# Low halves of the operand sums made in pairs, and modulation sums moved to the last down projection, in an eight-core encoder block

## The chip, the cores and the metric

The kernel runs on the 8 cores of one Trainium2 chip. Each core computes its own 128 of the 1024 positions and, for those, the 512 positions before them that its attention reads; the cores exchange nothing. The metric is the device time in microseconds of the slowest core. Times are medians of several executions; the traces show one profiled execution of each kernel.

## The reference, cut to what matters

One layer, all in float32, model width 1024, hidden width 2816:

```python
mod = (silu(c) @ w_ada + b_ada).reshape(B, 3, 3, 1024)   # shift, scale, gate for 3 sub-layers
h = rms_norm(x, g0) * (1 + scale0) + shift0
x = x + 0.5 * (1 + gate0) * (silu(h @ Wg) * (h @ Wu)) @ W_down      # macaron FFN 1
h = rms_norm(x, g1) * (1 + scale1) + shift1
q, k, v, xc, B, C = split(h @ w_in)
A = chunked_attention(norm(q), norm(k), v, rel_bias)     # own chunk of 64 and 8 before it
Bc = B * causal_dwconv3(C * xc)
x = x + (1 + gate1) * concat(rms_norm(A), rms_norm(Bc)) @ w_out
h = rms_norm(x, g2) * (1 + scale2) + shift2
x = x + 0.5 * (1 + gate2) * (silu(h @ Wg2) * (h @ Wu2)) @ W_down2   # macaron FFN 2
x = rms_norm(x, g_final)
```

The change lies in the first FFN and in the sums that make `mod`.

## The kernel before, in words

**Products.** Every large matmul is made of three: an operand is split into a high half (a copy rounded to a shorter type, made by ScalarE, `split_hi`, line 653) and a low half (what the rounding left, made by VectorE, `split_lo`, line 978), and TensorE multiplies high by high, high by low and low by high (`product`, line 1442). The three matmuls have 320 moving columns, half of the 640 positions.

**First FFN.** The 22 tiles of 128 hidden units go through in five parts (`PARTS`, 4, 5, 4, 5, 4 tiles). In each part TensorE runs one *unit* for every hidden tile (gate and up projection, transposed, so that hidden units lie on partitions) and then a *down projection* of the part: eight output tiles m = 0 to 7, each the sum over the part's hidden tiles, which VectorE scales by the gate and adds to the residual `x` (line 1168). Units 0 to 3 are plain: four weight blocks of 512 columns, 96 matmuls each. From unit 4 on a unit has seven blocks of 12 matmuls, Strassen's scheme with seven products: the left operands are b11, t2, t3, t1, b21, t4, b22 (`PRODUCTS`), where t1 to t4 are sums of quarters of the input h (`window_sums`), and some weight blocks are sums made by GpSimd (`weight_sums`, line 580). The partial results are put together by VectorE (`combine`, line 1102) with the names u, ub and sil in the trace; the sixth block of a unit may only start when the second combination, `ub`, is done. The product of SiLU(gate) and up is written into `sil` (line 1109 in plain units, 1139 in the others), ScalarE makes its high half, and GpSimd (line 593), or VectorE for the last unit of a part (line 1158), its low half `hid_lo`.

**Operand sums.** GpSimd makes the first half of t1 to t4 (line 564), VectorE the second half after unit 1 (line 1149), ScalarE their four high halves after unit 2 (line 793), and VectorE their four low halves, each 128x1280 and written over the sum itself, in the order t2, t3, t1, t4 (line 1153) right behind its work of unit 2. TensorE needs them first in unit 4, t4 as its sixth block.

**Part 0's down projection.** TensorE runs hidden tiles 0 to 2 of m = 0 and 1, waits for `hid_done` (the `sil` of unit 3), runs hidden tiles 0 to 2 of m = 2, waits for `hid_ready` (`hid_lo` of unit 3), runs the last hidden tile of m = 0, 1 and 2, and then m = 3 to 7 whole. From m = 4 on it waits for the residual of m - 4. Unit 4 waits for six residuals.

**Modulation sums.** A row of 128 outputs of `mod` is one VectorE instruction over 1024 columns (`ada_sum`, line 987, destination `ada_ring` in the trace) on a 512 KB piece of `w_ada`. There are 72 of them; the first 16 run before the first unit. The other 56 are laid out by `ADA_AT`: a dictionary from a block's number n to a sum's number, in order. VectorE runs the sum after its work for block n (`later_ada`). ScalarE's queue issues the load of the sum after that one when it comes by block n (`next_ada`, `load_ada`, line 732); the ring has two slots, so a load waits for the sum two before it. The order of the sums is: gates of the first sub-layer, one for every m of a down projection, then shift, scale and gate of the other two.

**Order.** Each engine's order is written out by hand. VectorE's after block n of a unit: combination or product, low halves of the weight blocks that n frees (`FREED`), the modulation sum of n. In a down projection, for each m: residual, low half of the weights, modulation sum. SyncE's queue loads the weights, 512 KB each, as their ring slots come free; before the loads of the later stages it waits for the last modulation sum, since the rows loaded there lie over the ring.

Of the kernel before, what the change touches and what calls it, by code (L numbers as in the profile page):

```python
# [5 lines left out]
F32 = mybir.dt.float32  # L6
F32R = mybir.dt.float32r
ALU = mybir.AluOpType
# [8 lines left out]
KD = D // P  # L17
# [31 lines left out]
OPW = KH * HALF  # L49
# [3 lines left out]
PARTS = (4, 5, 4, 5, 4)  # L53
# [9 lines left out]
UNIT, DOWN = [], []  # L63
# [84 lines left out]
ADA_START = 2 * KD  # L148


ADA_AT = [UNIT[2] + 2, UNIT[2] + 3] + [UNIT[3] + i for i in (0, 1, 2)]
for p in range(NP):
    for G in range(max(PLAIN, PART0[p]), PART0[p] + PARTS[p]):
        ADA_AT.append(UNIT[G] + 1)
    if p < NP - 1:
        ADA_AT += range(DOWN[p], DOWN[p] + KD * PARTS[p] // 4 - (PARTS[p] - 3))
    else:
        ADA_AT += range(DOWN[p], DOWN[p] + KD, 2)
LATE_ADA = {UNIT[G] + 1 for G in range(PLAIN, KF)}
ADA_AT = dict(zip(ADA_AT, range(ADA_START, len(ADA))))  # L160
assert len(ADA_AT) == len(ADA) - ADA_START
ADA_RING, ADA_SLOTS = 2, 6
# [9 lines left out]
def build(nc, xw, w_ada, small, rows, weights, bias_rows, mask, out):  # L172
# [12 lines left out]
    op_hi = at("op_hi", len(OPERANDS) * OPW, F32R, R_H)  # L185
    op_lo = at("op_lo", len(OPERANDS) * OPW, F32R, R_H + 35 * KB)
    op_f = at("op_f", len(OPERANDS) * OPW, F32, R_H + 35 * KB)
# [106 lines left out]
    with ctx:  # L294
# [22 lines left out]
        t_pool, t_dve, t_hi_done, t_ready = (sem(n) for n in ("t_pool", "t_dve", "t_hi_done", "t_ready"))  # L317
# [118 lines left out]
        def op(t, name, k, w=HALF):  # L436

            a = OPERANDS.index(name) * OPW + k * HALF
            return t[:, a:a + w]
# [520 lines left out]
        def _(dve):  # L960
# [30 lines left out]
            def later_ada(n):  # L991

                if n in ADA_AT:
                    ada_sum(ADA_AT[n])

            def sum_bases():

                for sub in range(3):
                    a, b = (SM_BADA + mod_col(sub, part, 0) for part in (SCALE, GATE))
                    g = SM_GN + sub * KD  # L1000
                    link(nc.vector.scalar_tensor_tensor(sm[:, a:a + KD], sm[:, a:a + KD], 1.0, sm[:, g:g + KD],
                                                        ALU.add, ALU.mult))
                    link(nc.vector.tensor_scalar(sm[:, b:b + KD], sm[:, b:b + KD], 1.0, 1.0 if sub == 1 else 0.5,
                                                 ALU.add, ALU.mult))
# [88 lines left out]
            for p in range(NP):  # L1093
                for g in range(PARTS[p]):
# [53 lines left out]
                                    dve.wait_ge(t_dve, 4 * (i - KH // 2) + j)  # L1148
                                nc.vector.tensor_tensor(dst, a, c, ALU.subtract).then_inc(t_dve, 1)
                    if G == 2:  # L1150
                        for i, name in enumerate(("t2", "t3", "t1", "t4")):
                            dve.wait_ge(t_hi_done, i + 1)
                            nc.vector.tensor_tensor(op(op_lo, name, 0, OPW), op(op_f, name, 0, OPW),  # L1153
                                                    op(op_hi, name, 0, OPW).bitcast(F32), ALU.subtract).then_inc(t_ready, 1)

                dve.wait_ge(hid_ready, G)
                dve.wait_ge(hid_hi_done, G + 1)
# [3 lines left out]
                    later_ada(UNIT[PART0[p] + PARTS[p] - 1] + 1)  # L1161
                if p == NP - 1:
                    break
                for m in range(KD):
                    dve.wait_ge(chunk_done, down_tile_at(p, m, PARTS[p] - 1)[0] + 1)
                    dve.wait_ge(*mod_of(0, GATE, m))
                    xm = halves(xk(m))
                    nc.vector.scalar_tensor_tensor(xm, both(down_pair(p, m)), mcol(0, GATE, m), xm, ALU.mult, ALU.add)\
                        .then_inc(x_done, 1)
                    for n in down_blocks(p, m):  # L1170
                        for q in FREED[n]:
                            split_lo(q)
                        later_ada(n)

            def last_residual(e, m):

# [770 lines left out]
```

## Time and profile before

| | |
|---|---|
| median of the runs (2 runs) | 719.98 us (719.27 to 720.68) |
| the profiled execution's own time | 720.29 us |
| its span, slowest core (the eight: 713.7 to 718.3) | 718.3 us |
| TensorE matmul busy | 672.5 us, 94% |
| TensorE weight loads busy | 626.8 us, 87% |
| VectorE busy | 589.9 us, 82% |
| ScalarE busy | 332.1 us, 46% |
| GpSimd busy | 259.3 us, 36% |
| read from HBM | 131.45 MB, 184 GB/s over the span |

Times in rows are microseconds from the start of the slowest core's span. A line of the order of time gives start, length, engine, line of the kernel, operation, what is written from what, shape, and in brackets how long the engine had been idle before it and what ended the wait. The busy time of an engine in a stretch is not its peak: matmuls overlap, so each shows 0.31 us though a new one starts every 0.15 us. PE is TensorE, DVE VectorE, ACT ScalarE, POOL GpSimd, SP SyncE; ACTq is ScalarE's queue issuing a DMA. The stages are: start and first modulation sums to about 60 us, first FFN to about 470, projections and attention to about 600, second FFN and output to the end.

### The profile page before, as it was taken

The numbers are of one execution on the slowest core, as the hardware profiler recorded it, in microseconds if no ns is written. First come the engines' busy times: TensorE is split into PE (matmuls) and PEld (weight loads), VectorE is DVE, ScalarE is ACT, GpSimd is POOL, SyncE is SP. The second block draws the span as 40 slices with busy tenths as digits, with TensorE's granted clock in tenths as the row PEclk, the third lists the DMA queues.
The fourth block names the chain that finished last, engine by engine and source line by source line (L and its number), as shares of the span: only waits on it lengthen the run. The fifth ranks groups of instructions, "written<-read, shape, count | busy, mean of one in ns | idle before, by whom it ended". The sixth has DMA issues, their size and how long they took to land.

```text
span 718.3 us, 10688 instructions; the slowest of 8 cores (713.7 to 718.3 us)
## 1 busy us (share of the span) xinstructions
PE 672.5 (94%) x4086; PEld 626.8 (87%) x4086; DVE 589.9 (82%) x771; ACT 332.1 (46%) x527; POOL 259.3 (36%) x161
## 2 busy tenths in 40 slices
PE   2599989899999999999999999999999998999995
PEld 1489989899999999999999999998888777787873
DVE  3898989699878998799968897668526698999986
ACT  4436512344322453144521354254625555988772
POOL 0005434363414624356233451242006643043333
PEclk9999999999999999999999999999999999999999
DMA  8986636433635264623644345419733649999980
GB/s 250 310 244 173 185 100 178 135 128 101 252 123 172 95 220 154 206 89 93 224 154 147 121 173 184 140 36 289 234 134 90 184 136 311 341 323 325 342 292 29
DMA packets 37345, 133.18 MB, mean 185 GB/s; under 512 B 4369, under 2 KB 4881, under 8 KB 37168
## 3 DMA queue, kind: packets, MB, share of 16 engines
q1 hardware_dynamic: 28944, 102.63, 44.2%
q10 hardware_dynamic: 8064, 29.36, 13.0%
q8 instruction: 32, 0.52, 0.3%
q0 software_dynamic: 288, 0.52, 0.3%
q14 instruction: 17, 0.14, 0.1%
HBM read 131.45 MB, written 0.52 MB: 184 GB/s over the span
## 4 chain that ended last, share of the span: by engine, by line
PE 73%; DVE 15%; issue 4%; DMA 3%; ACT 2%; SPq 1%; POOL 1%; ACTq 0%; POOLq 0%; DVEq 0%
PE pair L1442 69%; DVE w_lo L978 7%; DMA raw<-weights 3%; DVE ada L987 1%; DVE op_lo L1153 1%; PE pair L1736 1%; DVE ada_ring L987 1%; PE pair L1704 1%; ACT w_hi L653 1%; DVE h_f L1027 1%; DMA ada_ring<-w_ada 1%; PE pair L1729 1%; SPq L497 1%; POOL w_lo L550 0%; DVE op_lo L1034 0%
## 5 line engine op out<-in xcount | busy, mean ns | idle before, releaser
L978 DVE TENSOR_TENSOR w_lo<-raw,w_hi 128x512 fp32r<-128x512 f32 (+1 forms) x200 | 238.3, 1208 | 47.8 <-ACT w_hi L653 47.1
L653 ACT CAST w_hi<-raw 128x512 fp32r<-128x512 f32 (+1 forms) x212 | 170.9, 818 | 153.9 <-PE pair L1442 113.6
L1442 PE MATMUL pair<-op_hi,w_hi 128*128 128x320 f32 x600 | 187.9, 313 | 11.7 <-DVE op_lo L1034 3.5
L1442 PE MATMUL pair<-op_lo,w_hi 128*128 128x320 f32 x600 | 186.5, 311 | 0.0
L1442 PE MATMUL pair<-op_hi,w_lo 128*128 128x320 f32 x600 | 186.5, 311 | 0.0
L1442 PEld LDWEIGHTS pair<-op_hi,w_hi 128*128 128x128 f32 x600 | 113.5, 189 | 15.3 <-DVE b_lo L1034 5.3
L1442 PEld LDWEIGHTS pair<-op_lo,w_hi 128*128 128x128 f32 x600 | 113.6, 189 | 0.0
L1442 PEld LDWEIGHTS pair<-op_hi,w_lo 128*128 128x128 f32 x600 | 113.6, 189 | 0.0
L1442 PE MATMUL pair<-hid_hi,w_hi 128*128 128x320 f32 (+2 forms) x352 | 109.8, 312 | 2.7 <-DVE sil L1109 2.4
L1442 PE MATMUL pair<-hid_hi,w_lo 128*128 128x320 f32 (+2 forms) x352 | 109.5, 311 | 0.0
L1442 PE MATMUL pair<-hid_lo,w_hi 128*128 128x320 f32 (+2 forms) x352 | 109.4, 311 | 0.0
L580 POOL TENSOR_TENSOR wsum<-raw 128x512 f32<-128x512 f32 x36 | 63.1, 1754 | 108.0 <-DVE w_lo L978 95.6
L987 DVE CUSTOM_DVE_ANT_0 ada_ring<-ada_ring,s_row,sm 128x1024 f32<-128x1024 f32 x62 | 84.6, 1365 | 13.3 <-DMA ada_ring<-w_ada 12.0
L653 ACT CAST w_hi<-wsum 128x512 fp32r<-128x512 f32 x72 | 44.5, 621 | 97.2 <-PE pair L1442 82.3
L1442 PE MATMUL pair<-w_hi,h_hi 128*128 128x512 f32 x216 | 85.9, 398 | 1.2 <-DVE w_lo L978 0.7
L1442 PE MATMUL pair<-w_hi,h_lo 128*128 128x512 f32 x216 | 84.3, 390 | 0.0
L1442 PE MATMUL pair<-w_lo,h_hi 128*128 128x512 f32 x216 | 84.1, 389 | 0.0
L978 DVE TENSOR_TENSOR w_lo<-wsum,w_hi 128x512 fp32r<-128x512 f32 x72 | 75.0, 1049 | 0.1
L1442 PEld LDWEIGHTS pair<-hid_hi,w_hi 128*128 128x128 f32 x352 | 66.8, 190 | 3.2 <-DVE sil L1109 2.6
L1442 PEld LDWEIGHTS pair<-hid_lo,w_hi 128*128 128x128 f32 x352 | 66.7, 190 | 0.0
L1442 PEld LDWEIGHTS pair<-hid_hi,w_lo 128*128 128x128 f32 x352 | 66.7, 190 | 0.0
L593 POOL TENSOR_TENSOR hid_lo<-sil,hid_hi 128x640 fp32r<-128x640 f32 x17 | 31.7, 1868 | 83.8 <-ACT hid_hi L756 83.8
(185 smaller groups left out, 896.9 us busy)
## 6 DMA issues: line engine op xcount, KB each, us to landing
raw<-weights SPq DMA_DIRECT2D x164, 512.0 KB, 6.9
ada_ring<-w_ada ACTq DMA_DIRECT2D x56, 512.0 KB, 4.4
ada<-w_ada SPq DMA_DIRECT2D x10, 512.0 KB, 7.8
ada_ring<-w_ada SPq DMA_DIRECT2D x6, 512.0 KB, 13.1
bias<-bias_rows SPq DMA_DIRECT2D x8, 320.0 KB, 8.4
x<-xw SPq DMA_DIRECT2D x3, 640.0 KB, 7.7
row<-rows SPq DMA_DIRECT2D x1, 1536.0 KB, 17.4
x<-xw SPq DMA_DIRECT2D x2, 320.0 KB, 10.6
```

Of the source, the lines that this page charges most:

```text
L497: sp.dma_start(w, w_ada[ADA[t]]).then_inc(loaded_sem, 16)
L580: nc.gpsimd.tensor_tensor(dst, x0, x1, f).then_inc(wsum_done, 1)
L593: nc.gpsimd.tensor_tensor(hid_lo[g][:], sil[G % 2][:], hid_hi[g][:].bitcast(F32), ALU.subtract).then_inc(hid_ready, 1)
L653: nc.scalar.copy(block_part(w_hi, n, 0, width(n)), source(n)).then_inc(hi_done, 1)
L978: nc.vector.tensor_tensor(lo, source(n), hi.bitcast(F32), ALU.subtract).then_inc(lo_dve, 1)
L987: nc.vector.tensor_tensor_reduce(out=w, in0=w, in1=s_row[:], scale=factor, scalar=sm[:, SM_BADA + f:SM_BADA + f + 1], op0=ALU.mult, op1=AL ...
L1027: nc.vector.scalar_tensor_tensor(h_f[:, k * T:(k + 1) * T], xk(k), mcol(0, SCALE, k), r, ALU.mult, ALU.mult)\
L1153: nc.vector.tensor_tensor(op(op_lo, name, 0, OPW), op(op_f, name, 0, OPW), op(op_hi, name, 0, OPW).bitcast(F32), ALU.subtract).then_inc(t_ ...
L1442: mm = nc.tensor.matmul(dst, a, b, start=first and i == 0, stop=read_between or (last and i == 2), skip_group_check=read_between)
L1704: return nc.tensor.matmul(pair[score_pair(h)][:, e * BANK:e * BANK + HALF], q_t[r, h // 2 * P:(h // 2 + 1) * P], k_sb[r, a:a + HALF], star ...
L1729: mm = nc.tensor.transpose(pair[P_PAIR][:, t * P:(t + 1) * P], s_buf[h % 2][:, t * P:(t + 1) * P], ident[:])
L1736: mm = nc.tensor.matmul(bank[Y_BANK][:, h * HD:(h + 1) * HD], p_t[h % 2][:, t * P:(t + 1) * P], v_sb[:, t * DA + h * HD:t * DA + (h + 1) * ...
```

## The change

The low halves of t2 and t3 stay where all four were, after unit 2. That of t1 is made after VectorE's `hid_lo` of unit 3, ahead of the down projection of part 0, and that of t4 inside that down projection, after the work of m = 2. The places of the modulation sums change: unit 3 has one instead of three, the last down projection has m = 0, 1, 2, 4, 6 instead of 0, 2, 4 (the fourth entry there, m = 6, had no sum left). Every sum in between sits at the place where the one two after it was. The new `max(1, ...)` gives the same number as before for parts of 4 and 5 tiles.

```diff
-ADA_AT = [UNIT[2] + 2, UNIT[2] + 3] + [UNIT[3] + i for i in (0, 1, 2)]
+ADA_AT = [UNIT[2] + 2, UNIT[2] + 3, UNIT[3]]
 for p in range(NP):
     for G in range(max(PLAIN, PART0[p]), PART0[p] + PARTS[p]):
         ADA_AT.append(UNIT[G] + 1)
     if p < NP - 1:
-        ADA_AT += range(DOWN[p], DOWN[p] + KD * PARTS[p] // 4 - (PARTS[p] - 3))
+        ADA_AT += range(DOWN[p], DOWN[p] + KD * PARTS[p] // 4 - max(1, PARTS[p] - 3))
     else:
-        ADA_AT += range(DOWN[p], DOWN[p] + KD, 2)
+        ADA_AT += [DOWN[p] + m for m in (0, 1, 2, 4, 6)]
...
+            def low_t(i):
+
+                name = ("t2", "t3", "t1", "t4")[i]
+                dve.wait_ge(t_hi_done, i + 1)
+                nc.vector.tensor_tensor(op(op_lo, name, 0, OPW), op(op_f, name, 0, OPW), op(op_hi, name, 0, OPW).bitcast(F32),
+                                        ALU.subtract).then_inc(t_ready, 1)
...
                     if G == 2:
-                        for i, name in enumerate(("t2", "t3", "t1", "t4")):
-                            dve.wait_ge(t_hi_done, i + 1)
-                            nc.vector.tensor_tensor(op(op_lo, name, 0, OPW), op(op_f, name, 0, OPW),
-                                                    op(op_hi, name, 0, OPW).bitcast(F32), ALU.subtract).then_inc(t_ready, 1)
+                        low_t(0)
+                        low_t(1)
...
                 if p == NP - 1:
                     break
+                if p == 0:
+                    low_t(2)
                 for m in range(KD):
...
                         for q in FREED[n]:
                             split_lo(q)
                         later_ada(n)
+                    if p == 0 and m == 2:
+                        low_t(3)
```

## Rows read from the trace of the kernel before

**Rows 1.** Chain that ended last, shares of the span by engine, from the page.

```profile
PE 73%; DVE 15%; issue 4%; DMA 3%; ACT 2%; SPq 1%; POOL 1%; ACTq 0%; POOLq 0%; DVEq 0%
```

**Rows 2.** Windows: stretch, length, busy us of each engine (instructions), granted clock, DMA share, GB/s.

```profile
78.00:162.00 84.00, 79.02 (x524) 77.99 (x522) 75.12 (x92) 29.23 (x47) 37.83 (x21) 0.98 0.48 143
162.00:470.00 308.00, 307.81 (x2087) 307.56 (x2085) 262.76 (x352) 114.80 (x205) 121.94 (x73) 1.00 0.46 154
...
100.00:104.00 4.00, 3.23 (x13) 3.23 (x14) 2.45 (x3) 1.25 (x2) 0.00 (x0) 0.65 0.96 270
136.00:140.00 4.00, 3.04 (x21) 3.08 (x22) 4.00 (x6) 0.62 (x1) 3.33 (x3) 1.00 0.00 0
```

**Rows 3.** TensorE's matmuls in order of time, from the down projection of part 0.

```profile
92.95 0.31 PE L1442 MATMUL pair<-hid_hi,w_hi 128*128 128x320 f32 x1
...
98.08 0.31 PE L1442 MATMUL pair<-hid_hi,w_lo 128*128 128x320 f32 x1
100.77 0.42 PE L1442 MATMUL pair<-hid_hi,w_hi 128*128 128x320 f32 x1 [2.38 <-DVE sil L1109]
...
101.93 0.47 PE L1442 MATMUL pair<-hid_hi,w_lo 128*128 128x320 f32 x1
...
105.56 0.41 PE L1442 MATMUL pair<-hid_hi,w_hi 128*128 128x320 f32 x1 [0.34 <-DVE hid_lo L1158]
...
136.96 0.39 PE L1442 MATMUL pair<-op_hi,w_hi 128*128 128x320 f32 x1 [2.10 <-issue]
...
162.45 0.41 PE L1442 MATMUL pair<-op_hi,w_hi 128*128 128x320 f32 x1 [0.19 <-DVE ub L1102]
```

**Rows 4.** VectorE in order of time, from the four low halves to residual m = 0.

```profile
85.54 9.72 DVE L1153 TENSOR_TENSOR op_lo<-op_f,op_hi 128x1280 fp32r<-128x1280 f32 x4 [0.58 <-ACT op_hi L793]
95.18 1.78 DVE L978 TENSOR_TENSOR w_lo<-raw,w_hi 128x512 fp32r<-128x512 f32 x1
...
99.90 0.81 DVE L1109 TENSOR_TENSOR sil<-pair,sil 128x640 f32<-128x640 f32 x1
...
102.87 1.29 DVE L987 CUSTOM_DVE_ANT_0 ada_ring<-ada_ring,s_row,sm 128x1024 f32<-128x1024 f32 x1 [1.55 <-DMA ada_ring<-w_ada]
...
106.74 0.89 DVE L1168 SCALAR_TENSOR_TENSOR x<-pair,mod,x 128x640 f32<-128x640 f32 x1 [1.23 <-PE pair L1442]
```

**Rows 5.** Line 1153 alone (ns min/median/max), and a 1024-column low half of weights.

```profile
L1153 DVE TENSOR_TENSOR op_lo<-op_f,op_hi x4: 2199/2584/2585, 85.5 to 92.7; 128x1280 fp32r<-128x1280 f32 x4
...
477.81 1.22 DVE L978 TENSOR_TENSOR w_lo<-raw,w_hi 128x1024 fp32r<-128x1024 f32 x1
```

**Rows 6.** ScalarE's SiLU of unit 3; GpSimd's first weight sum of unit 5.

```profile
88.89 0.70 ACT L765 ACTIVATE sil<-pair 128x640 f32<-128x640 f32 x1
...
110.99 2.19 POOL L580 TENSOR_TENSOR wsum<-raw 128x512 f32<-128x512 f32 x1 [14.57 <-DVE w_lo L978]
```

**Rows 7.** VectorE in part 0's down projection: residual m = 6, sum behind it.

```profile
124.31 0.88 DVE L1168 SCALAR_TENSOR_TENSOR x<-pair,mod,x 128x640 f32<-128x640 f32 x1
...
131.18 1.29 DVE L987 CUSTOM_DVE_ANT_0 ada_ring<-ada_ring,s_row,sm 128x1024 f32<-128x1024 f32 x1 [5.40 <-DMA ada_ring<-w_ada]
```

**Rows 8.** Modulation loads, us to landing: all; those issued near 121.5, 460.5 and 446.

```profile
ada_ring<-w_ada ACTq DMA_DIRECT2D x56, 512.0 KB, 4.4
...
ada_ring<-w_ada ACTq DMA_DIRECT2D x1, 512.0 KB, 9.6
...
ada_ring<-w_ada ACTq DMA_DIRECT2D x1, 512.0 KB, 3.2
...
ada_ring<-w_ada ACTq DMA_DIRECT2D x1, 512.0 KB, 5.5
```

**Rows 9.** Last down projection: sum of m = 0, residuals from m = 7, TensorE's statistics.

```profile
458.66 1.28 DVE L987 CUSTOM_DVE_ANT_0 ada_ring<-ada_ring,s_row,sm 128x1024 f32<-128x1024 f32 x1
...
469.59 1.40 DVE L1183 SCALAR_TENSOR_TENSOR x<-pair,mod,x 128x384 f32<-128x384 f32 x3 [1.46 <-PE pair L1442]
...
470.26 0.83 PE L1465 MATMUL pair<-ones,acc 128*128 128x1 f32 x6
```

## The prediction

> **What bounds the kernel now.** I read the chain of waits first: three quarters of the span is TensorE [rows 1]. The windows say where TensorE is not the chain: between 162 and 470 us it is busy 307.81 of 308 us, between 78 and 162 only 79.02 of 84 [rows 2]. So only what happens before 162 us, or a new wait after it, can move the end; a shift at 162 is handed on whole, because everything up to 470 is matmul behind matmul.
>
> Then TensorE's own order of time [rows 3]. A down tile's matmuls follow each other at (98.08 - 92.95)/35 = 0.1466 us. After the 36th (m = 0 and 1, three of four hidden tiles) it waits 2.38 us for the product `sil` of unit 3, runs the 18 of m = 2 slowly (0.47 us in the row against 0.31; the window's granted clock is 0.65 [rows 2], so part of it is at 1.2 GHz instead of 2.4), and waits again, 0.34 us for `hid_lo`, until 105.56. Those 18 took 105.22 - 100.77 = 4.45 us instead of 2.64: 1.8 lost to the clock. Unhindered, the 54 matmuls from 92.95 would end at 92.95 + 54 x 0.1466 = 100.87. **This place costs 4.69 us.** Unit 4 then lacks its second combination: its sixth block starts at 136.96 after 2.10 us. From 98.23 to 162.45, where the sixth block of unit 6 starts [rows 3], stand 156 + 168 + 60 = 384 matmuls, 56.3 us at full pitch; TensorE took 64.2. **7.9 us is all that is to be had here.**
>
> Why is `sil` late? VectorE's order [rows 4]: from 85.54 to 95.26 it makes all four low halves, then a weight low half (1.78), a modulation sum, another weight half and another sum, and only at 99.90 `sil`. After it comes a third sum, which waits for its load until 102.87, and `hid_lo` behind that. All of that queue is what the change edits.
>
> **The change, part by part.** Low halves: two remain ahead of unit 3. Of the four, the first took 2.20, the others up to 2.58 [rows 5], 9.72 together; two away frees about 4.9 us. Sums: unit 3 loses two of its three (the second and third). With one low half and one weight half each as in the rows, VectorE is at `sil` about 85.54 + 4.7 + 1.7 (weight half) + 1.2 (sum) + 1.4 (weight half) = 94.5. ScalarE has its SiLU from 88.89 [rows 6], and the last matmul of unit 3 ends at 92.95, so neither holds it. TensorE asks for `sil` at 98.23: the first stall goes, with 3 us to spare. `hid_lo`, behind `sil` (0.8) and two weight halves (about 2.4), takes 0.8 itself and is there near 98.5, needed at 100.87. Third low half right behind it: ends near 101, before the first residual is due at 105.56 - 4.69 + 0.88 = 101.75. It costs nothing; its cover is VectorE's wait for the first down tile, and without that it would cost its 1.5 to 2.6.
>
> So the residual of m = 0 moves from 106.74 to 102.05, 4.7 earlier. From there VectorE, not TensorE, sets the pace: six steps took 124.31 - 106.74 = 17.57, 2.93 each [rows 4, 7], against 24 x 0.1466 = 3.52 a tile on TensorE that has three tiles' start. **The fourth low half lies in this queue** (after m = 2), on the path. No row has it without GpSimd at work. From below: 1.22 us for 1024 columns [rows 5] makes 1.5 for 1280. From above: 2.58. GpSimd starts its sums one step after m = 0 [rows 6] and is in them when this one runs, so I take 1.9, between the ends. The residuals from m = 3 on are then 4.7 - 1.9 = 2.8 earlier. TensorE starts unit 4 at 100.87 + 138 x 0.1466 = 121.1 and wants six residuals; the sixth ends near 102.05 + 5 x 2.93 + 1.9 + 0.9 = 119.5. No wait, but only 1.6 to spare.
>
> The Trainium skill (SBUF — State Buffer, "Who interferes with whom") says that a VectorE `tensor_tensor` with both inputs in SBUF shuts GpSimd's reads out, and is shut out by them, for a whole instruction. By that rule the fourth half would wait out a GpSimd sum and cost the upper end, 2.6, and the forecast be 0.7 later. The trace agrees in kind: the weight half at 95.18 took 1.78 us for 512 columns with GpSimd at work (it was until 110.99 - 14.57 = 96.4), one of 1024 columns without it 1.22.
>
> **What is late next.** After m = 6 VectorE waits 5.40 us for the load of its next sum [rows 7]. That load took 9.6 us (issued near 131.18 - 9.6 = 121.6), where a lone one takes 3.2 [rows 8]; two weight loads and another modulation load were under way. Its issue is tied by the two-slot ring to the sum two before it, and the two weight loads to VectorE's low half of the last block of unit 4, at m = 4. All of them are on VectorE's own clock, so this wait moves along with it rather than shrinking; only the sum's number changes (two lower). VectorE then runs on without a gap, and TensorE waits for its `ub` at the sixth block of units 4, 5 and 6. That chain keeps its 2.8: unit 4's sixth block starts near 136.96 - 2.8 = 134.2. TensorE, now earlier, gets there at 100.87 + 198 x 0.1466 = 129.9. **Its wait grows from 2.1 to 4.3 us**: most of the 4.7 is given back here.
>
> A clock cost comes with it. After the 2.38 us wait TensorE lost 1.8 us to the lower clock; after the 2.10 us wait the clock stayed full [rows 2, 3]. With 4.3 us I expect the fall. Between the sixth blocks of units 4 and 6 stand 168 matmuls, 24.6 us, and they took 162.45 - 136.96 = 25.5, because VectorE was the slower; that 0.9 is room in which TensorE can lag unseen. So 1.8 - 0.9 = 0.9 shows at 162 us (bounds 0 and 1.8). Gain at 162: 2.8 - 0.9 = 1.9.
>
> **The moved sums.** The list of places has as many loads and sums as before (56), each sum now runs where the one two after it ran. Two are new in the last down projection: it has sums at m = 0, 1, 2, 4, 6 where it had 0, 2, 4. The `max(1, ...)` alters no value for parts of 4 and 5 tiles. VectorE has 2 x 1.28 us more work there, in its waits for TensorE, but with two slots a load can start only after the sum two before it. The sum at m = 2 needs a load issued at the end of the sum of m = 0, 458.66 + 1.28 = 459.95; the one at m = 6 needs a load issued after the sum of m = 2 and the residual behind it. With latency t, residual m = 7 starts at 459.95 + t + 1.2 + 0.6 + t + 1.2 = 462.95 + 2t, where it started at 469.59 [rows 9], right ahead of TensorE's statistics at 470.26. With the lone load's t = 3.2 nothing is late, with 4.4, the median of all these loads [rows 8], 2.2. No weight load is under way, so I stay nearer the lone one: t = 3.7, **0.7 late**. The two added loads stand in ScalarE's queue ahead of its squares of m = 1 and 2, and their waits are for sums that end before those squares can start. SyncE's queue waits for the last sum ahead of the row load, but first for the end of the whole down projection, which is later, so that costs nothing; GpSimd's queue holds only squares there and shifts along.
>
> **Sum.** 2.8 - 0.9 - 0.7 = 1.2 off the profiled execution's 720.29, so 719.1. That execution stands 0.3 above the median of the runs, 719.98, hence **718.8**. Its own range, with 1.5 to 2.6 for the fourth half, 0 to 0.9 for the clock and 0 to 2.2 for the last down: 716.8 to 721.0.
>
> **Rivals.**
> *The load is not late (0.2).* For: 9.6 us is far above the median of 4.4 and the 3.2 of a lone load [rows 8]. Against: the two weight loads that share the engines come at the same step. If it landed within 4 us, the chain would gain another 5.4, TensorE's own pace would bind, and 7.9 - 0.7 = 7.2 would be won: 712.8; with half of it, and no fall of the clock, 2.8 + 2.7 - 0.7 = 4.8: 715.2. The Trainium skill (DMA: Bandwidth & Descriptors, "Anatomy of one DMA — SWDGE (gpsimd) path") fits a lone DMA as about 2.0 us plus bytes over 436e3, an estimate of 3.2 us here. The lone load agrees, the crowded one does not.
>
> *The last down projection becomes the stall (0.13), the case of the other side.* Place: the sums at m = 2 and m = 6, TensorE's statistics behind them. Price: 2t - 6.64. At the 5.5 us of the load at 446 us [rows 8] this is 4.4, so 4.4 - 1.9 = 2.5 worse than now: 722.5. It decides the sign from 2t - 6.64 = 1.9, t = 4.3 us. Against it: no weight load is under way there, and the three loads of that stretch came without a wait.
>
> *The stall at unit 3 stays (0.07).* If `sil` were held by something that the sum does not have (a weight half that waits for ScalarE), the change would not do what it says and the time would be 720 to 720.5. VectorE was never idle there, which speaks against it.
>
> **How the numbers follow.** Forecast 0.6, load in time 0.2, late last sums 0.13, no effect 0.07. The range leaves out the far half of the second and most of the third: 714.3 to 721.5. Two per cent, about what a measurement of this kernel can tell from no change, is 14.4 us; no case reaches it. Faster 0.01, within 0.98, slower 0.01.
>
> **What would show it.** Right: no wait of TensorE near 98 and granted clock 1.00 there; residual m = 0 at 102; a wait of 4 us at unit 4's sixth block, with the modulation load of m = 6 at 8 us or more; that block of unit 6 near 160.5; statistics of the last down about 0.7 us behind their matmuls. Wrong: the wait at unit 4 under 2 us (first rival), or TensorE idle over 2 us near 470 (second).

## The result and the profile after

Over 16 runs of the changed kernel and 15 of the kernel before, the medians are 721.98 and 720.29 us; the ratio is **1.0027, 95% interval [1.0019, 1.0035]**, some 1.9 us slower (1.7 by the two medians). The forecast was 1.2 us faster; 721.98 lies above its range of 714.3 to 721.5. The profiled execution took 721.96 us. Its slowest core is core 1, where core 0 was in the rows of before; the cores of one execution differ by 4.4 to 4.6 us, so absolute times are compared only with the other cores in view. In some executions one die shows a lower clock and takes some per cent longer; medians and ratios below leave these out.

The chain of the changed kernel by engine (shares as in [rows 1]):

```profile
PE 80%; DVE 11%; issue 3%; DMA 2%; ACT 2%; POOL 1%; SPq 0%; ACTq 0%; POOLq 0%; DVEq 0%
```

VectorE lost four points and TensorE won seven (core 1 against core 0 of before), which fits the shorter waits at the start. The windows of core 1 (columns as in [rows 2]):

```profile
78.00:162.00 84.00, 80.44 (x538) 80.20 (x537) 75.03 (x92) 30.82 (x50) 40.75 (x23) 0.98 0.45 127
162.00:470.00 308.00, 304.61 (x2064) 304.14 (x2062) 263.34 (x353) 114.49 (x206) 119.69 (x71) 1.00 0.54 157
100.00:104.00 4.00, 4.00 (x29) 4.00 (x28) 3.29 (x5) 1.38 (x3) 0.00 (x0) 1.00 0.39 131
130.00:140.00 10.00, 7.60 (x41) 7.63 (x42) 9.63 (x13) 2.14 (x5) 6.15 (x4) 0.83 0.39 135
470.00:475.00 5.00, 4.89 (x29) 4.92 (x30) 0.64 (x2) 1.40 (x3) 2.32 (x3) 0.66 0.00 0
```

Between 78 and 162 us TensorE has 14 matmuls more than core 0 of before, at 100 us it is busy throughout at full clock. But the long stretch is no longer solid: 304.61 of 308 us instead of 307.81, and right behind it the clock stands at 0.66. VectorE at the first down projection, in order of time:

```profile
97.25 1.48 DVE L1000 TENSOR_TENSOR op_lo<-op_f,op_hi 128x1280 fp32r<-128x1280 f32 x1
100.72 0.88 DVE L1175 SCALAR_TENSOR_TENSOR x<-pair,mod,x 128x640 f32<-128x640 f32 x1 [1.98 <-PE pair L1451]
...
108.58 1.36 DVE L987 CUSTOM_DVE_ANT_0 ada_ring<-ada_ring,s_row,sm 128x1024 f32<-128x1024 f32 x1 [0.87 <-DMA ada_ring<-w_ada]
...
109.87 2.58 DVE L1000 TENSOR_TENSOR op_lo<-op_f,op_hi 128x1280 fp32r<-128x1280 f32 x1
...
120.46 0.87 DVE L1175 SCALAR_TENSOR_TENSOR x<-pair,mod,x 128x640 f32<-128x640 f32 x1
...
126.62 1.28 DVE L987 CUSTOM_DVE_ANT_0 ada_ring<-ada_ring,s_row,sm 128x1024 f32<-128x1024 f32 x1 [4.69 <-DMA ada_ring<-w_ada]
```

The third low half (97.25) lies in a wait that is left over even so, 1.98 us. The fourth (109.87) takes 2.58 on every core. GpSimd is at work then, until 111.09:

```profile
107.30 1.56 POOL L580 TENSOR_TENSOR wsum<-wsum,raw 128x512 f32<-128x512 f32 x1
108.81 2.28 POOL L580 TENSOR_TENSOR wsum<-raw 128x512 f32<-128x512 f32 x1
```

The load behind m = 6 is late as in [rows 7]. Between 78 and 475 us TensorE of core 1 has three waits of over 0.3 us, these two and 0.92 us for `hid_lo` at 277.64:

```profile
132.40 0.38 PE L1451 MATMUL pair<-op_hi,w_hi 128*128 128x320 f32 x1 [3.56 <-issue]
...
470.11 0.80 PE L1474 MATMUL pair<-ones,acc 128*128 128x1 f32 x6 [2.58 <-POOL acc L538]
```

**The second is the loss.** In [rows 9] these column sums follow the matmuls without a wait. How the last down projection runs now, VectorE, ScalarE and GpSimd together:

```profile
455.40 0.62 DVE L1192 SCALAR_TENSOR_TENSOR x<-pair,mod,x 128x384 f32<-128x384 f32 x1 [2.51 <-PE pair L1451]
...
461.12 1.28 DVE L987 CUSTOM_DVE_ANT_0 ada_ring<-ada_ring,s_row,sm 128x1024 f32<-128x1024 f32 x1 [1.64 <-DMA ada_ring<-w_ada]
...
463.58 2.97 POOL L538 TENSOR_TENSOR acc<-acc,sq 128x384 f32<-128x384 f32 x2 [2.45 <-ACT sq L667]
463.77 1.90 DVE L987 CUSTOM_DVE_ANT_0 ada_ring<-ada_ring,s_row,sm 128x1024 f32<-128x1024 f32 x1 [0.31 <-DMA ada_ring<-w_ada]
...
465.61 1.13 DVE L1192 SCALAR_TENSOR_TENSOR x<-pair,mod,x 128x384 f32<-128x384 f32 x2
466.25 1.05 ACT L667 ACTIVATE sq<-x 128x384 f32<-128x384 f32 x2 [2.22 <-DVE x L1192]
466.68 1.28 DVE L987 CUSTOM_DVE_ANT_0 ada_ring<-ada_ring,s_row,sm 128x1024 f32<-128x1024 f32 x1
466.85 3.12 POOL L538 TENSOR_TENSOR acc<-acc,sq 128x384 f32<-128x384 f32 x2 [0.30 <-ACT sq L667]
467.90 1.39 DVE L1192 SCALAR_TENSOR_TENSOR x<-pair,mod,x 128x384 f32<-128x384 f32 x3
```

The residuals of m = 5 and m = 6 come together at 465.61, behind the sum of m = 4. ScalarE squares them from 466.25, GpSimd adds them one after the other, 3.12 us for two, until 466.85 + 3.12 = 469.97. The column sums start at 470.11. The last residual itself, m = 7, had been there since 468.5; TensorE reads its square directly, so it is not among GpSimd's six additions (m = 1 to 6). On all eight cores the column sums start 0.14 to 0.15 us behind the last of these additions, and 0.5 to 1.6 us behind the last residual.

The additions did not only come late, one of the last two also took longer. In the kernel before, with no sum at m = 6, they take 1.01 us each; core 0:

```profile
468.76 1.01 POOL L538 TENSOR_TENSOR acc<-acc,sq 128x384 f32<-128x384 f32 x1 [0.28 <-ACT sq L667]
```

In the changed kernel one of the two takes 1.8 to 2.0 us on every core, the one that runs while VectorE is in the sum of m = 6. It goes the other way too: on core 1 the sum of m = 4 (463.77) took 1.90 us, where the others in the rows took 1.28. In medians over the cores, counted from residual m = 0, the fifth addition starts 1.9 us later than before, the last two take 0.7 longer, and 0.35 us of that was slack: 2.3.

What core 1 shows holds for all eight. The table gives medians over the eight cores of each kernel's profiled execution (starts of instructions; "to sums" is from residual m = 0 of the last down projection to the column sums of the first stretch, "to next" from those to the column sums of the second; waits are TensorE's, the runs are medians). Below the first two rows stand the experiments of the next section. They ran on three chips, each with the kernel before beside it, so kernels of different groups are compared by their ratio. In b2 and f1 "to sums" holds three and fifteen more products.

| kernel | residual m = 0, first down | wait, unit 4 | residual m = 0, second down | residual m = 0, last down | to sums | to next | runs: median, ratio to before |
|---|---|---|---|---|---|---|---|
| before | 105.7 | 0.9 | 197.8 | 456.7 | 12.14 | 13.42 | 720.29 |
| changed | 100.9 | 3.4 | 195.6 | 454.5 | 14.42 | 14.93 | 721.98, 1.0027 |
| a1 | 101.3 | 2.8 | 195.9 | 454.4 | 12.14 | 13.42 | 718.31, 0.9967 |
| a2 | 103.3 | 1.0 | 194.9 | 453.6 | 14.63 | 16.48 | 722.26, 1.0030 |
| a3 | 100.8 | 2.7 | 195.0 | 456.5 | 12.14 | 13.42 | 722.61, 1.0036 |
| b1 | 101.0 | 2.8 | 195.5 | 454.1 | 12.85 | 13.43 | 719.52, 0.9990 |
| b4 | 100.6 | 2.9 | 194.7 | 453.9 | 13.03 | 13.40 | 719.43, 0.9997 |
| b2 | 100.9 | 2.8 | 194.4 | 453.1 | 14.49 | 16.84 | 722.77, 1.0047 |
| f1 | 101.0 | 3.0 | 195.8 | 454.6 | 14.52 | 17.10 | 724.63, 1.0070 |
| d1 | 100.8 | 2.9 | 195.8 | 454.4 | 12.46 | 13.40 | 719.39, 0.9999 |
| d2 | 101.6 | 0 | 191.3 | 449.9 | 12.47 | 13.39 | 713.96, 0.9921 |
| e1 | 105.2 | 0 | 194.9 | 454.3 | 12.45 | 13.40 | 718.78, 0.9981 |
| e2 | 101.4 | 0 | 191.1 | 449.8 | 12.42 | 13.39 | 713.38, 0.9910 |
| e3 | 102.8 | 0 | 191.1 | 449.9 | 12.47 | 13.40 | 713.00, 0.9901 |

Read down the first two rows: 4.8 us ahead at the first residual, 2.2 at the second down projection and still 2.2 at the last. Then 14.42 - 12.14 = 2.3 us go at the column sums, and 14.93 - 13.42 = 1.5 in the stretch behind them.

The 1.5 is the clock. One core escaped it, and that makes the cleanest comparison. The same window on cores 4 and 3 of the changed kernel:

```profile
470.00:475.00 5.00, 4.91 (x42) 4.93 (x43) 1.65 (x4) 2.27 (x5) 2.82 (x4) 1.00 0.00 0
```

```profile
470.00:475.00 5.00, 5.00 (x24) 5.00 (x25) 1.62 (x4) 0.84 (x2) 1.72 (x3) 0.50 0.00 0
```

Core 4 waited 2.22 us and went on at 2.4 GHz: 42 matmuls, and "to next" is 13.39 us there. Cores 0 and 3, whose waits of 2.18 and 2.19 us were no longer, did not escape. Core 3, at 1.2 GHz all through, did 24. Five cores needed 14.9 us, cores 3 and 6 16.5: a fall costs 1.5 or 3.1 us here. Busy time does not tell the two apart, the number of matmuls and the granted clock do.

### The profile page after: what moved, and what is told of

Its sections match the earlier page's. It is cut to its first block, busy times and chain, and to the rows that moved or that the text cites. A ratio compares the mean times of both kernels' runs of the same rounds, so it can differ in the third digit from the quotient of the medians.

```text
span 720.0 us, 10688 instructions; the slowest of 8 cores (715.6 to 720.0 us)
## 1 busy us (share of the span) xinstructions
PE 674.5 (94%) x4086; PEld 630.7 (88%) x4086; DVE 590.9 (82%) x771; ACT 332.8 (46%) x527; POOL 259.2 (36%) x161
## 4 chain that ended last, share of the span: by engine, by line
PE 80%; DVE 11%; issue 3%; DMA 2%; ACT 2%; POOL 1%; SPq 0%; ACTq 0%; POOLq 0%; DVEq 0%
PE pair L1451 76%; DVE w_lo L978 3%; DVE ada L987 2%; DMA x<-xw 1%; DVE ada_ring L987 1%; PE pair L1745 1%; DVE h_f L1034 1%; ACT w_hi L653 1%; PE pair L1713 1%; DMA ada_ring<-w_ada 1%; PE pair L1738 1%; DVE op_lo L1041 1%; PE pair L1823 1%; DVE acc L1017 0%; POOL w_lo L550 0%
## 5 line engine op out<-in xcount | busy, mean ns | idle before, releaser
L1451 PE MATMUL pair<-op_hi,w_hi 128*128 128x320 f32 x600 | 188.0, 313 | 12.2 <-issue 3.6
L987 DVE CUSTOM_DVE_ANT_0 ada_ring<-ada_ring,s_row,sm 128x1024 f32<-128x1024 f32 x62 | 88.4, 1425 | 12.2 <-DMA ada_ring<-w_ada 10.8
L978 DVE TENSOR_TENSOR w_lo<-wsum,w_hi 128x512 fp32r<-128x512 f32 x72 | 72.6, 1016 | 0.7 <-ACT w_hi L653 0.7
```

The source lines that it names most:

```text
L978: nc.vector.tensor_tensor(lo, source(n), hi.bitcast(F32), ALU.subtract).then_inc(lo_dve, 1)
L987: nc.vector.tensor_tensor_reduce(out=w, in0=w, in1=s_row[:], scale=factor, scalar=sm[:, SM_BADA + f:SM_BADA + f + 1], op0=ALU.mult, op1=AL ...
L1451: mm = nc.tensor.matmul(dst, a, b, start=first and i == 0, stop=read_between or (last and i == 2), skip_group_check=read_between)
```

## The experiments

### Which half of the change costs (a1, a2)

a1 keeps the low halves in pairs and puts the sums back:

```diff
-ADA_AT = [UNIT[2] + 2, UNIT[2] + 3, UNIT[3]]
+ADA_AT = [UNIT[2] + 2, UNIT[2] + 3] + [UNIT[3] + i for i in (0, 1, 2)]
...
-        ADA_AT += [DOWN[p] + m for m in (0, 1, 2, 4, 6)]
+        ADA_AT += range(DOWN[p], DOWN[p] + KD, 2)
```

> The low halves in pairs as in the changed kernel, the modulation sums back at their old places (two more at unit 3, three instead of five in the last down projection). Theory A (the two sums added to the last down projection cost about 4 us there, everything before it gained): TensorE meets the column sums of the first stretch without a wait, as before, and the kernel takes 717 to 718.5 us, 0.995 to 0.998 of the kernel before. Theory B (the third and fourth low half beside the first down projection and the wait that they make at unit 4 cost what the earlier residuals gain): 720 to 722 us, as the changed kernel.

Measured: 718.31 us, 0.9967 [0.9958, 0.9976]. The column sums follow without a wait on every core:

```profile
467.28 0.28 PE L1451 MATMUL pair<-hid_hi,w_lo 128*128 128x256 f32 x1
467.56 0.83 PE L1474 MATMUL pair<-ones,acc 128*128 128x1 f32 x6
```

a2 is the kernel before with the list of places of the changed one.

> The three sums moved as in the changed kernel, the four low halves left together after the third unit. Theory A: the wait of 2.2 to 2.6 us at the column sums and the slower clock after it are there in full, with about half of the gain at the first down projection: 721.5 to 723.5 us. Theory B: it gains what two sums of VectorE are worth in front of the first down projection and loses nothing: 717 to 719 us.

Measured: 722.26 us, 1.0030 [1.0020, 1.0040], "to sums" 14.63, "to next" 16.48. Theory A holds in both. The low halves in pairs gain 0.3% by themselves, the moved sums lose 0.3% by themselves; put together they lose 0.3%, not nothing. The sums do gain at the start (first residual at 103.3, from 105.7), but what is gained there is gained by the low halves too, and the loss at the end comes in full: TensorE waits 2.2 to 2.9 us at the column sums.

### Other places for the two sums (a3)

```diff
-        ADA_AT += range(DOWN[p], DOWN[p] + KD * PARTS[p] // 4 - max(1, PARTS[p] - 3))
+        ADA_AT += range(DOWN[p], DOWN[p] + KD * PARTS[p] // 4 - 1)
...
-        ADA_AT += [DOWN[p] + m for m in (0, 1, 2, 4, 6)]
+        ADA_AT += [DOWN[p] + m for m in (0, 2, 4)]
```

> The changed kernel, but the two sums that it adds to the last down projection stand at the last-but-one block of the second and of the fourth down projection, which held none. Theory A: the last down projection is that of the kernel before, all that was gained up to it stays: 716.5 to 718.5 us, 3 to 5 us under the changed kernel. Theory B: within 0.7 us of the changed kernel, 721 to 722.5 us. If the two blocks had no room either, a wait of TensorE at the end of these down projections shows it.

Measured: 722.61 us, 1.0036 [1.0022, 1.0050]. I had written 716.5 to 718.5: **a miss**. The last down projection is that of before (12.14, 13.42), so that part of the theory stands, but the two blocks were not free. Core 0, VectorE and then TensorE behind the second down projection:

```profile
229.28 1.35 DVE L987 CUSTOM_DVE_ANT_0 ada_ring<-ada_ring,s_row,sm 128x1024 f32<-128x1024 f32 x1 [1.51 <-DMA ada_ring<-w_ada]
```

```profile
234.28 0.42 PE L1451 MATMUL pair<-op_hi,w_hi 128*128 128x320 f32 x1 [1.89 <-DVE ub L1109]
```

The added sum waits 1.51 us for its load and takes 1.35 itself; VectorE is then 2.9 us late in a unit that it runs through without a gap, and TensorE waits 1.89 us for `ub`. The fourth down projection shows the same; from the second to the last, the kernel takes 261.5 us instead of 258.9. A block without a sum is no idle time: the place was empty because the unit behind it has none to give.

### Residual, load or addition (b1, b4)

b1 leaves out 376 of the 384 columns of GpSimd's additions in the first stretch:

```diff
-                nc.gpsimd.tensor_tensor(acc[:, SCOLS[e]], acc[:, SCOLS[e]], sq[k % 2][:, SCOLS[e]], ALU.add)\
+                cols = SCOLS[e] if e else slice(0, 8)
+                nc.gpsimd.tensor_tensor(acc[:, cols], acc[:, cols], sq[k % 2][:, cols], ALU.add)\
```

> The changed kernel with GpSimd's six additions of squares of the first stretch cut from 384 columns to 8, so that the statistics lack the rest. Theory A1 (the wait at the column sums is the serial chain residual, square, addition at 1.45 us each, behind residuals that came late): the wait falls from 2.2 to 2.6 us to 0.5 us or less, and the clock does not fall: 718.5 to 720 us. Theory A2 (the wait is for the last residual itself and its square on ScalarE): the wait keeps 1.5 us or more, 721 to 722 us.

Measured: 719.52 us, 0.9990 [0.9976, 1.0005]. The wait was to fall to 0.5 us or less; its median is 0.7. On core 0, with its new releaser:

```profile
469.15 0.83 PE L1475 MATMUL pair<-ones,acc 128*128 128x1 f32 x6 [0.80 <-DVE x L1193]
```

b4 leaves out the last three modulation loads; the sums then read what their slot holds:

```diff
-                    act.dma_start(w, w_ada[ADA[t]]).then_inc(loaded_sem, 16)
+                    if t < 69:
+                        act.dma_start(w, w_ada[ADA[t]]).then_inc(loaded_sem, 16)
...
-                dve.wait_ge(*ready)
+                dve.wait_ge(*(ready if t < 69 else ada_of(t - 2)))
```

> The changed kernel in which the last three modulation sums read what their slot of the ring still holds, their loads left out (so their results are not the reference's). Theory A1 (VectorE's time for the two more sums is the loss, 1.27 us each): the wait at the column sums keeps 1.5 us or more, the time 720.5 to 721.5 us. Theory A2 (the two-slot ring makes the later sums wait 1.0 and 0.6 us for their loads, and these come straight onto the last residuals): the wait falls to under 1 us, 718.5 to 720 us.

Measured: 719.43 us, 0.9997 [0.9985, 1.0010]. On core 0:

```profile
467.97 0.80 PE L1475 MATMUL pair<-ones,acc 128*128 128x1 f32 x6 [0.89 <-DVE x L1193]
```

In b4 the releaser in the row is not what TensorE waited for: the last residual ended at 467.50, and the last addition at 467.82, 0.15 us before the column sums, as in the changed kernel.

```profile
466.03 1.79 POOL L538 TENSOR_TENSOR acc<-acc,sq 128x384 f32<-128x384 f32 x1
```

So of the 2.3 us, the two more sums make 0.9 by their time alone (b4: 13.03 - 12.14), and the late loads the rest. Both work through the additions: with the loads late and the additions short, 0.7 is left (b1: 12.85 - 12.14), though the residual of m = 7 starts as late as in the changed kernel (12.2 us behind residual m = 0 in the median, 12.3 there, 11.5 before). Even in b4 most of the 0.9 is the last addition, 1.79 us beside a sum instead of 1.01. The two prices do not add up to 2.3, since each removal frees the same chain. In both the granted clock between 470 and 475 us is 1.00 on core 0, and "to next" is 13.4: with the wait down to 0.9 us or less the fall of the clock went too, on all cores of b4 and on seven of b1, and the runs are 2.2 to 2.7 us under the changed kernel by the ratios. (A wait of that length is not safe: core 3 of b1 fell behind 0.49 us, and f1 will show more.)

### Hiding the wait behind more products (b2, f1)

Both put the column sums, their spread and what follows on VectorE and ScalarE one (b2) or two (f1) output tiles later; on TensorE f1 has this:

```diff
-                    if e and m == 1:
+                    if e and m == 3:
                         pe.wait_ge(x_done, KD * NP)
                         stretch_stats(0, bank[6])
-                    elif e and m == 3:
+                    elif e and m == 5:
                         spread_rstd(1, *STRETCH[0], bank[2])
```

> The changed kernel with the column sums of the first stretch, their spread and what follows from them one output tile later on each engine, so that 12 more products of 1.7 us in all cover the wait. Theory A: the wait falls from 2.2 to 2.6 us to under 1 us and the clock stays at its upper level: 719.5 to 721 us. Rival (the delay only passes on to the V projection, whose first operands come 1.7 us later): a wait of 1.5 us or more in front of the V projection and 721.5 to 723 us.

Measured: 722.77 us, 1.0047 [1.0032, 1.0063]; the wait is still 1.9 to 2.2 us. The expectation held an error: tile m = 2 of the second stretch has three products left to do there, not twelve, so it covered 0.35 us and decided nothing. f1 was made for that.

> The changed kernel with the column sums of the first stretch two output tiles later. The tile m = 2 of the second stretch has only three products left to do there (0.12 us apart), which is why one tile hardly covered anything; m = 3 has twelve. Fifteen products cover 1.8 us of the wait of 2.2 to 2.6 us. Theory A (wait and the fall of the clock after it are the loss): the wait falls to 0.3 to 0.8 us, the granted clock stays at its upper level on most cores, and the kernel takes 719.5 to 721 us. Rival (the V projection waits in its place for operands that come 1.8 us later): a wait of 1 us or more in front of the V projection, and 721.5 to 723 us.

Measured: 724.63 us, 1.0070 [1.0052, 1.0088]. The rival was right. Core 0:

```profile
469.60 0.80 PE L1477 MATMUL pair<-ones,acc 128*128 128x1 f32 x6 [0.75 <-DVE x L1193]
...
481.39 0.47 PE L1454 MATMUL pair<-w_hi,h_hi 128*128 128x512 f32 x1 [2.62 <-DVE h_lo L1061]
```

The wait at the column sums shrank to 0.4 to 0.75 us, and one of 2.2 to 2.6 opened in front of the V projection on all eight cores. The clock fell even so, on core 0 already behind the 0.75:

```profile
470.00:475.00 5.00, 5.00 (x34) 5.00 (x34) 0.65 (x2) 2.45 (x5) 3.38 (x5) 0.73 0.01 3
```

What hangs on the column sums (power, spread, `h_tmp`, high and low halves) is on the path itself; work put between only moves the wait down.

### How many sums the last down projection takes, and the late load of m = 6 (d1, d2)

d1 has four sums there, m = 0, 2, 4, 6, and one more at unit 3 than the changed kernel. d2, whose edit is shown, has the same four, but all three sums at unit 3, and takes the one away that stood at m = 6 of the first down projection:

```diff
-ADA_AT = [UNIT[2] + 2, UNIT[2] + 3, UNIT[3]]
+ADA_AT = [UNIT[2] + 2, UNIT[2] + 3] + [UNIT[3] + i for i in (0, 1, 2)]
...
-        ADA_AT += range(DOWN[p], DOWN[p] + KD * PARTS[p] // 4 - max(1, PARTS[p] - 3))
+        ADA_AT += range(DOWN[p], DOWN[p] + KD * PARTS[p] // 4 - (2 if p == 0 else PARTS[p] - 3))
...
-        ADA_AT += [DOWN[p] + m for m in (0, 1, 2, 4, 6)]
+        ADA_AT += [DOWN[p] + m for m in (0, 2, 4, 6)]
```

> Low halves in pairs; of the two sums that the first experiment put back, one stays at unit 3 and one goes to the last down projection, which so holds four sums (m = 0, 2, 4, 6) instead of five. Theory A (each sum beyond three delays the residuals by what the last down projection has no slack for): the wait at the column sums is 0 to 1 us, the time 718.5 to 720 us, between the 718.7 with three and the 722 with five sums. Rival (the fifth sum with its load is what counts, the fourth is covered by the 1.5 us that VectorE idles before m = 5 and m = 6 with three sums): no wait, 717.5 to 718.7 us.

> Low halves in pairs, the five early sums at their old places, but the first down projection without the sum at m = 6 (its load came 3.5 us late) and the last with four sums. Theory A (that load sets the last residual, so the first combination of unit 4 and TensorE's wait of 3.2 us at its sixth block): the wait falls under 0.5 us and the kernel takes 715 to 717 us. Rival (low halves of the weights and wsum set the combination): the wait stays over 2 us, 718 to 720 us.

Measured: d1 719.39 us, 0.9999 [0.9988, 1.0009]; d2 **713.96 us, 0.9921 [0.9904, 0.9939]** (three runs, hence the width), faster than the 715 to 717 us expected. The fourth sum costs 12.46 - 12.14 = 0.3 us; the fifth, in the changed kernel, 2.0 and the clock. The 0.3 is the slower addition alone: on six cores of d1 the residual of m = 7 starts no later than before and the last addition starts no later, but takes 1.67 to 1.70 us instead of 1.01 beside the sum of m = 6. On core 1:

```profile
465.54 1.67 POOL L538 TENSOR_TENSOR acc<-acc,sq 128x384 f32<-128x384 f32 x1 [0.28 <-ACT sq L667]
```

Core 2 of d2, VectorE at the end of the first down projection:

```profile
121.98 0.87 DVE L1175 SCALAR_TENSOR_TENSOR x<-pair,mod,x 128x640 f32<-128x640 f32 x1
122.77 0.68 DVE L978 TENSOR_TENSOR w_lo<-wsum,w_hi 128x512 fp32r<-128x512 f32 x1
123.37 0.87 DVE L1175 SCALAR_TENSOR_TENSOR x<-pair,mod,x 128x640 f32<-128x640 f32 x1
...
127.17 0.49 DVE L1109 TENSOR_TENSOR ub<-pair,u 128x320 f32<-128x320 f32 x1 [0.73 <-PE pair L1451]
```

and of d1, where the residual of m = 6 stands at 121.86:

```profile
127.87 1.28 DVE L987 CUSTOM_DVE_ANT_0 ada_ring<-ada_ring,s_row,sm 128x1024 f32<-128x1024 f32 x1 [4.54 <-DMA ada_ring<-w_ada]
...
129.08 0.88 DVE L1175 SCALAR_TENSOR_TENSOR x<-pair,mod,x 128x640 f32<-128x640 f32 x1
```

Without the sum the last residual follows at 123.37 instead of 129.08, and VectorE waits for TensorE at `ub`, not the other way round. TensorE has no wait at unit 4 on any core and reaches the second down projection 4.5 us sooner. The window from 130 to 140 us, of d1 and then of d2:

```profile
130.00:140.00 10.00, 6.36 (x33) 6.39 (x34) 9.62 (x13) 2.53 (x5) 6.15 (x4) 0.83 0.19 57
```

```profile
130.00:140.00 10.00, 10.00 (x70) 10.00 (x69) 8.57 (x13) 5.37 (x10) 5.84 (x4) 1.00 0.55 159
```

33 against 70 matmuls: TensorE's wait of 3.69 us and the fall of its clock went together, 4.5 us at the second down projection and 5.4 in the runs. The profiled executions differ by 0.8 us more in the attention stage, which none of the two edits touches; the last section is about that.

### Whether the low halves matter without that load, and two refinements (e1, e2, e3)

e1 is the kernel before with the two edits of d2 to its list of places (no sum at m = 6 of the first down projection, 0, 2, 4, 6 in the last), its low halves untouched.

> The kernel before, low halves untouched (four together after the third unit), with only the sum at m = 6 of the first down projection moved to m = 6 of the last (its places there 0, 2, 4, 6). If the late load behind that sum was the bound at unit 4, TensorE's wait of 2.1 us at the sixth block goes and the low halves in pairs add their 4 us on top in the earlier kernel without it: here 716 to 718 us. If the late load and the late low halves hide each other (the residuals of the first down projection start at 106 us and VectorE is behind anyway), the wait stays at 1.5 us or more and the time at 719 to 720.5 us.

Measured: 718.78 us, 0.9981 [0.9972, 0.9991]. The wait at unit 4 is gone, as the first theory says, but the time lies between the two expectations: the stalls at unit 3 stay. TensorE of core 0:

```profile
100.90 0.53 PE L1442 MATMUL pair<-hid_hi,w_hi 128*128 128x320 f32 x1 [2.35 <-DVE sil L1109]
105.82 0.42 PE L1442 MATMUL pair<-hid_hi,w_hi 128*128 128x320 f32 x1 [0.48 <-DVE hid_lo L1158]
```

In per cent to before: load alone -0.19, low halves alone -0.33 (a1), both -0.79 (d2). The runs carry the 0.8 us (0.11%) of the last section in some kernels and perhaps not in others, so the traces are the cleaner witness: at the second down projection the three are 2.9, 1.9 and 6.4 us ahead of before. Each stall hides part of the other; only together do they give what they hold.

e2 is d2 with the last sums at m = 0, 1, 3, 5. e3 is d2 with the third and fourth low half both in front of the first residual:

```diff
                 if p == 0:
                     low_t(2)
+                    low_t(3)
...
-                    if p == 0 and m == 2:
-                        low_t(3)
```

> The kernel with low halves in pairs, five early sums and no sum at m = 6 of the first down projection, but the four sums of the last down projection at m = 0, 1, 3, 5 instead of 0, 2, 4, 6, so that none stands in front of the last residual. Theory A (a sum costs only where it delays the last residuals): the wait of 0.5 us at the column sums goes on the cores that have one, 713 to 714.2 us. Rival (a sum at m = 1 makes the next load late and pushes the middle residuals, which the additions of GpSimd follow one by one): the wait grows to 1 us or more, 714.5 to 716 us.

> As the kernel with the block at m = 6 free and the last sums at 0, 2, 4, 6, but with the third and the fourth low half both in front of the first residual of the first down projection, where GpSimd rests. The fourth then takes 1.4 to 1.5 us instead of 2.57 us, and the first residual starts 1.4 to 1.5 us later. If that residual is not what TensorE waits for (it needs the fourth only for m = 4): the same time, 713.5 to 714.7 us. If it is, 714.7 to 716 us with a wait of up to 1.5 us near 103 us.

Measured: e2 **713.38 us, 0.9910 [0.9896, 0.9925]**, e3 713.00 us, 0.9901 [0.9886, 0.9915]. Neither can be told from d2 or from the other; by the ratios all three beat the kernel before by 6 to 7 us and the changed one by 8 to 9. "To sums" is 12.42 in e2 and 12.47 in d2: placing the sums away from the last residual is worth 0.05 us. In e3 the first residual comes 1.2 us later (102.8), with no wait of TensorE for it above 0.3 us. It also shows what made the fourth low half slow: ahead of GpSimd's sums it takes 1.48 us on all eight cores, like the third. Core 0, both in one row:

```profile
100.41 2.88 DVE L1000 TENSOR_TENSOR op_lo<-op_f,op_hi 128x1280 fp32r<-128x1280 f32 x2
```

## Why the prediction was wrong

**What held.** No wait near 98 us, clock 1.00 there. Residual m = 0 is 4.8 us ahead of before in the median, forecast 4.7. (The forecast of 102.05 for its start was for core 0, where it stood at 106.74 before; the median was 105.7, and is 100.9 now.) The load behind m = 6 moved along instead of shrinking: issued at 117.68, landed at 126.62, 8.9 us. TensorE's wait at unit 4 grew by 2.5 us, from 0.9 to 3.4 in the medians, forecast 2.2, from 2.1 to 4.3: the prediction read it from core 0, where the wait before was the longest of the eight. Gain handed on at the second down projection: 2.2 in the median, forecast 1.9.

**The fourth low half, 1.9 forecast, 2.58 measured.** I took a value between the bounds; it was the upper one. The third took 1.48 without GpSimd, the lower bound of 1.5. This is the step at which the prediction set the page against the trace: the Trainium skill (SBUF — State Buffer, "Who interferes with whom") has VectorE and GpSimd wait out each other's whole instruction, hence 2.6. The trace agrees with it. Nor is there anything between the bounds: e3 has 1.48 us on all eight cores, a1 1.48 on the two cores that reach this half when GpSimd's sum is over, and 2.57 to 2.58 on the other six. The term was 0.7 too small: from residual m = 3 on the queue is 2.35 us ahead instead of 2.8.

**The clock at unit 4, 0.9.** It did fall on six of eight cores (granted clock 0.8 to 0.9 between 128 and 145 us). But in the medians the sixth block of unit 4 starts 2.4 us ahead of before and that of unit 6 2.1: only 0.3 is lost between them, not 0.9. This error and the one in the fourth low half cancel, so that the 1.9 forecast for this stage came out near the measured 2.2 in part by luck.

**The step that failed is "the moved sums", the term of 0.7.** It followed VectorE alone, and there it came out near: the residual of m = 7 starts 0.8 us late in the median (12.3 behind residual m = 0 instead of 11.5). The loads of the stretch, on core 1:

```profile
ada_ring<-w_ada ACTq DMA_DIRECT2D x3, 512.0 KB, 3.8
```

with which 462.95 + 2t gives 470.6. The residual of m = 7 starts at 467.90 on core 1, which is 458.12 - 455.40 = 2.72 (the starts of residual m = 0) ahead of the core in [rows 9]: 470.62. That this agrees is luck on this core: its sum of m = 6 did not wait for a load, as it does in the prediction, but followed the sum of m = 4, whose load took 4.8 us and which itself took 1.90 instead of 1.28. On four of the eight cores the sum of m = 6 did wait 0.3 to 0.8 us for its load. With the additions cut (b1) the wait is 0.7 in the median. But TensorE does not wait for the residual alone. The squares that ScalarE makes of m = 1 to 6 are added by GpSimd, strictly in order, at 1.0 us each or 1.8 to 2.0 beside one of VectorE's sums; two residuals released together by one late sum need 2.9 to 3.1 us behind the first square. I followed VectorE to its last instruction and wrote of GpSimd that its squares "shift along". The term measured 2.3, and 1.5 more for the clock, which I had asked about at unit 4 and not here: 3.8 instead of 0.7. With 2.2 at the start that is 1.6 slower instead of 1.2 faster.

The second rival had the place, the sign and the size (4.4 late, 722.5), but got there with both loads at 5.5 us, and the loads of this stretch took 3.2 to 5.4 us on the eight cores, 3.7 in the median. Its threshold, t = 4.3, was wrong for the same reason: with the additions in the sum, the loss exceeds the gain at 3.8 already. Its chance of 0.13 was too low for a place whose slack I had read for VectorE alone.

The first rival was right as a mechanism but it was no consequence of this change. The load is worth nearly what it said (5.4 there; between d1 and d2 4.5 at the second down projection), and nothing in the change took it away.

**What is left over.** By medians over the cores the changed kernel is 2.2 us behind at the second column sums, 1.4 at the end of attention and 2.0 at the end of the span. The terms above make 1.6 of the first 2.2; four cores also wait 0.4 to 0.9 us for `hid_lo` near 277 us, where one core of before waited 0.5, and why is open. The 0.8 it gets back is the subject of the last section; the 0.6 that it loses in the last stage stays open.

## What to carry to other kernels

Follow a delayed result to the instruction that waits, through every engine in between, and write down each one's time per item, alone and beside the other engines' work: a serial chain that just keeps up at 1.0 us an item, and takes 1.8 to 2.0 for one beside a sum, turns two results that come together into a wait of its own. Ask at every new wait of TensorE, not only the one under study, what the clock does after it. Before filling a gap in a schedule, read the busy time of the engine in the unit *behind* the gap. Where two stalls follow each other, price them together, since each alone shows 0.2 to 0.3% here and both 0.8%. And read a wait on all cores before pricing it: the slowest core had 2.1 us at unit 4 where the median had 0.9.

## What the hardware showed unexpectedly

One and the same low half of 1024 columns took 3.40 us in some kernels and 1.22 in others, at the same point of the attention stage, started in each within 0.03 us of GpSimd's same DMA instruction. Before and e2, core 0 of each:

```profile
575.00 0.51 POOL L622 DMA_DIRECT2D u<-u_own  x1
575.03 3.40 DVE L978 TENSOR_TENSOR w_lo<-raw,w_hi 128x1024 fp32r<-128x1024 f32 x1
...
579.31 0.74 PE L1729 MATMUL pair<-ident,s_buf 128*128 128x128 f32 x5 [1.19 <-DVE p_t L1253]
```

```profile
566.79 0.52 POOL L622 DMA_DIRECT2D u<-u_own  x1
566.81 1.22 DVE L978 TENSOR_TENSOR w_lo<-raw,w_hi 128x1024 fp32r<-128x1024 f32 x1
```

The long one holds TensorE up by 1.19 us, and from the second column sums to the end of attention near 610 us the kernels take 127.9 us with it (before, a1, d1, e3, f1) and 127.1 without it (the other nine). All eight cores of a profiled execution agree, and none of the edits touches that stage. With one profiled execution of each kernel it is not shown whether it goes by kernel or by execution, and so not whether the medians of the runs carry it. What decides it stays open; it is worth 0.8 us, as much as a term of such a sum.
